# A channel mixer whose up-projection takes seven half-depth products per gate and value block, with the down-projection as a stage of its own

### What does this kernel compute?

```python
D_MODEL = 1024; SEQ = 1024; DEC_BATCH = 8; DEC_SEQ = 8; D_FF = 3 * D_MODEL; FFN_CONV_W = 3
...
    x = x + jnp.einsum('btd,de->bte', g_a * y_a + g_b * y_b, lp['w_out'])
    h2 = rms_norm(x, lp['norm_ffn'])
    up = jnp.einsum('btd,df->btf', h2, lp['w_up'])
    up_c, new_ffn_buf = causal_dwconv(up, ffn_buf, lp['ffn_conv_w'], lp['ffn_conv_b'])
    act = jax.nn.gelu(up_c[..., :D_FF]) * up_c[..., D_FF:]
    x = x + jnp.einsum('btf,fd->btd', act, lp['w_down'])
...
y_prompt = rms_norm(yp, norm_final)
```

### What was edited?

Gate and value block are handled as a pair, with the depth cut into two halves of 512 and the tokens into two pieces (2x256 and 2x288 columns, each piece's two halves the columns of a 2x2 block product). With A the weights (A11, A12: gate; A21, A22: value) and B the tokens, seven products in place of eight give the four blocks of the result. Weight sums S1 to S4 are made on GpSimd for each pair; token sums T1 to T4 once. Some products accumulate on one another in PSUM, so ScalarE copies partial sums out ("snaps") before the next product goes on. The four results are put together in `U` by VectorE (`parts`) and ScalarE (`corner`); convolution and gelu then work on all 1088 columns at once. Activations go out to HBM. The down-projection follows as three passes over the token tiles, each of which reads all of `w_down` and its activations again; `x2` is also kept in HBM. The part that filled the stage before (`first_unit`) goes; a high and low split of the tokens there becomes a plain copy.

```diff
-            def first_unit(cc, ks):
...
+P1, P2, P6, P5, P7, P3, P4 = range(7)
+PRODUCTS = [("A11", "B11", "u", True), ("A12", "B21", "w", True), ("S2", "T2", "u", False), ("S1", "T1", "v", True),
+            ("S3", "T3", "u", False), ("S4", "B22", "v", False), ("A22", "T4", "u", False)]
+NP = DFF // 128
+PN = (256, 288)
+DT = 3
...
         @block.tensor
+            def product(n, i, p):
...
+                elif i == P1:
+                    pe.wait_ge(la_done, n)
+                    pe.wait_ge(c21_done, 2 * (n - 1) + p + 1)
...
+                if i == P6:
+                    pe.wait_ge(snap_done, cnt(n, SNAP1, p))
+                if i == P7:
+                    pe.wait_ge(snap_done, cnt(n, SNAP2, p))
+                if i == P3:
+                    pe.wait_ge(snap_done, cnt(n, SNAP5, p))
+                if i == P4:
+                    pe.wait_ge(c_done, cnt(n, C22, p))
+                    pe.wait_ge(lv_done, n + 1)
+                for k in range(4):
+                    for j, (w, x) in enumerate(((wh, xh), (wh, xl), (wl, xh))):
+                        l_ = pe.matmul(ps[:, BANK[bank] + p, 0:PN[p]], w[:, k, :], x[:, k, :],
...
+            def body(n):
+                for p in range(2):
+                    for i in range(7):
+                        product(n, i, p)
+                    if p == 0 and not first(n):
...
+                        turn_states(n - 1, 6)
+            all_pairs(pe, body)
...
+                for r in range(DT):
+                    pe.wait_ge(dlo_done, block_count(g, it, r))
+                    pe.wait_ge(alo_done, block_count(g, it, r))
...
+                            l_ = rows(g, q, hf, r, begins, end_of(g, it, r))
...
+                    l_.then_inc(dn_done, 1)
...
+            for g in range(3):
+                all_blocks(pe, g, down)
         @block.sync
+            def load_down(g, it, r):
...
+                    sp.wait_ge(dn_done, block_count(g, it, r) - DT)
...
+                sp.dma_start(d_raw[r][:, :], w_dn[:, bass.ds(f, 1), :].rearrange("p a n -> p (a n)"))\
+                  .then_inc(d_in[r], 16)
...
+                    sp.dma_start(a_raw[r][:, :], row[:, 384 * g:384 * (g + 1)]).then_inc(d_in[r], 16)
         @block.scalar
+                snap(n, SNAP1, 0)
+                tap(n - 1, 1)
+                gelu(n - 1)
+                snap(n, SNAP2, 0)
+                high_value(n)
+                snap(n, SNAP5, 0)
+                corner(n, 0)
...
+                tap(n, 0)
+                corner(n, 1)
         @block.vector
+                conv(n - 1, 1)
+                states(n - 1)
+                prepare(n)
+                dve.wait_ge(prm_done, n + 1)
+                parts(n, C11, 0)
+                parts(n, C22, 0)
+                multiply(n - 1)
...
+                conv(n, 0)
         @block.gpsimd
+                else:
+                    low_value(n)
+                if not last_(n):
+                    sums(n + 1)
+                    for name in ("S2", "S1", "S3", "S4"):
+                        low_sum(n + 1, name)
```

More of the change, by code:

```diff
@@ L2165, in _ @@
                .then_inc(mdlo_done, 1)
[L2166 to L2172, removed]
+            for t in range(4, 7):
+                norm(t)
             residual(NT - 1)
             norm(7)
-            low(5)
             norm(8)
[L2177 to L2181, removed]
-                              ALU.subtract)
@@ new lines, with first, last_, third @@
+RAW_AT = {("T2", 0): 86016}
+DT = 3
+DGROUP_BANKS = [(2, 3, 6, 7, 0, 1), (4, 5, 2, 3, 6, 7), (0, 1, 4, 5, 2, 3)]
+D_TILES = [0, 1, 2, 3, 4, 5, NT - 1, 6, 7]
+D_NORMS = [0, 1, 2, 3, 4, 5, 6, NT - 1, 7]
+def first(n):
+    return isinstance(n, int) and n == 0
+def last_(n):
+    return isinstance(n, int) and n == NP - 1
+def third(n):
+    return not (isinstance(n, int) and n < 2)
+def upc(n, i, p):
+    return 14 * n + 7 * p + i + 1
+def cnt(n, j, p):
+    return 6 * n + 3 * p + j + 1
+def quarter_of(ht, name, p):
+    n, k, x = PN[p], 4 * (int(name[1]) - 1), int(name[2]) - 1
+    return ht[:, k:k + 4, POFF[p] + n * x:POFF[p] + n * (x + 1)]
@@ L2204, in mixer @@
[L2204 to L2214, removed]
@@ new lines, in mixer @@
+    fold = sb("y_fold", [128, NS], F32, 222592)
+    Y = [sb("f_yg", [128, NY], F32, 0), sb("f_yv", [128, NY], F32, 4416)]
+    st_rows = sb("f_st_rows", [2 * NST, 128], F32, 8832)
+    x2r = [sb(f"y_x2_{u}", [128, D], F32, 9344 + 4096 * u) for u in range(3)]
+    gain = sb("y_gain", [128, D], F32, 21632)
+    junk = sb("y_junk", [128, D], F32, 25728)
+    w_at = (34816, 43008, 126976)
+    d_hi = [sb(f"d_hi{u}", [128, D], F32R, w_at[u]) for u in range(3)]
+    d_lo = [sb(f"d_lo{u}", [128, D], F32R, w_at[u] + 4096) for u in range(3)]
@@ new lines, in mixer @@
+    d_raw = [sb(f"d_raw{u}", [128, D], F32, w_at[u] + 4096) for u in range(3)]
+    a_slot = [sb(f"d_a{u}", [128, 768], F32R, 136192 + 3072 * u) for u in range(3)]
+    a_raw = [sb(f"d_araw{u}", [128, 384], F32, 136192 + 3072 * u + 1536) for u in range(3)]
+    yn = [sb(f"y_yn{u}", [128, D], F32, 51200 + 4096 * u) for u in range(3)]
+    eps = c.eps
+    prm_in = sem("u_prm_in")
+    prm_done = sem("prm_done")
+    rg_in = sem("u_rg_in")
+    rv_in = sem("rv_in")
+    ta_done = sem("u_ta_done")
@@ new lines, in mixer @@
+    gl_done = sem("gl_done")
+    av_done = sem("av_done")
+    act_out = sem("act_out")
+    stc_done = sem("f_stc_done")
+    st_t = sem("f_st_t")
+    str_done = sem("f_str_done")
+    st_out = sem("f_st_out")
+    d_in = [sem(f"d_in{u}") for u in range(3)]
+    dhi_done = sem("dhi_done")
+    dlo_done = sem("dlo_done")
+    ahi_done = sem("ahi_done")
+    alo_done = sem("alo_done")
+    dn_done = sem("dn_done")
+    td_done = sem("td_done")
+    add_done = sem("add_done")
+    x2_in = [sem(f"x2_in{u}") for u in range(3)]
@@ L2256, in mixer @@
+    settled = sem("st_settled")
+    pe_settled = sem("pe_settled")
     w_dn = ins["w_down"].rearrange("o (k p) n -> p (o k) n", p=128)
[L2260 to L2272, removed]
@@ L2296, in wait_before, with all_pairs, all_blocks @@
-    def wait_before(eng, semaphore, f, per, i, back):
-        if not (first(f) and i - back < 0):
-            eng.wait_ge(semaphore, per * f + i - back + 1)
+    yp, ys = flat(outs["y_prompt"]), flat(outs["y_sample"])
+    def all_pairs(eng, body):
+        body(0)
+        body(1)
+        with eng.Fori(2, NP - 1) as n:
+            body(n)
+        body(NP - 1)
+    def all_blocks(eng, g, body):
+        body(g, 0)
+        body(g, 1)
+        with eng.Fori(2, NP // DT - 1) as it:
+            body(g, it)
+        body(g, NP // DT - 1)
@@ new lines, in block_count, with end_of, gate_raw, value_raw @@
+    def block_count(g, it, r):
+        return NP * g + DT * it + r + 1
+    def end_of(g, it, r):
+        return isinstance(it, int) and it == NP // DT - 1 and r == DT - 1
+    def gate_raw(n):
+        return c.f_raw[:, 0, :, :] if first(n) else rG
+    def value_raw(n):
+        return c.f_raw[:, 1, :, :] if first(n) else rV
+    def sum_raw(n, name):
+        return c.s_raw[name] if first(n) else sT[:, S_SLOT[name], :, :]
+    def weights_of(n, name):
+        if name in ("A11", "A12"):
+            h_, l_ = (c.f_whi0, c.f_wlo0) if first(n) else (hA, lA)
+            k = slice(0, 4) if name == "A11" else slice(4, 8)
+            return h_[:, k, :], l_[:, k, :]
+        if name == "A22":
+            return hV, lV
+        return hS[:, S_SLOT[name], :, :], lS[:, S_SLOT[name], :, :]
@@ new lines, in final_rows, with store_states @@
+    def final_rows(i):
+        t = D_NORMS[i]
+        return ps[0:NS, 6:8, :].rearrange("p a n -> p (a n)") if t == NT - 1 else x2r[D_TILES.index(t) % 3][:, :]
+    def store_states(eng, n):
+        eng.wait_ge(str_done, n + 1)
+        eng.sem_inc(settled, 1)
+        for i in range(2):
+            col = 128 * n + DFF * i
+            at = NST * i
+            eng.dma_start(flat(outs["ffn_conv_prompt"])[:, bass.ds(col, 128)], st_rows[at:at + 2, :])\
+               .then_inc(st_out, 16)
+            eng.dma_start(flat(outs["ffn_conv_sample"])[:, bass.ds(col, 128)], st_rows[at + 2:at + NST, :])\
+               .then_inc(st_out, 16)
@@ L2360, in _, with down @@
+            all_pairs(sp, body)
+            store_act(NP - 1)
+            def down(g, it):
+                if not (g == 0 and isinstance(it, int) and it == 0):
+                    for r in range(DT):
+                        load_down(g, it, r)
+                    if g == 0 and isinstance(it, int) and it == 1:
+                        store_states(sp, NP - 1)
+            for g in range(3):
+                all_blocks(sp, g, down)
+            for i in range(NT - 3, NT):
                 sp.wait_ge(yn_done, i + 1)
-                if t < NT - 1:
-                    sp.dma_start(yp[128 * t:128 * (t + 1), :], yn[i % 3]).then_inc(y_out[i % 3], 16)
+                if D_NORMS[i] < NT - 1:
+                    t = D_NORMS[i]
```

(259 more changed lines are left out.)

814 lines of the change are left out of this document (408 added, 406 removed).

### Where does the old version spend its time?

How to read it: one execution, slowest core, us unless ns; L and a number is a source line. 1 busy time by engine, 2 the same in 40 slices (tenths; PEclk the granted TensorE clock), 3 DMA queues, 4 the chain that set the end, 5 groups by cost and what they waited for, 6 DMA issues and landing times. The chain is left out here.

```text
span 1936.0 us, 37599 instructions
## 1 busy us (share of the span) xinstructions
PE 1887.3 (97%) x13112; PEld 1712.6 (88%) x13112; DVE 1278.9 (66%) x2835; ACT 868.7 (45%) x1686; POOL 43.7 (2%) x78
## 2 busy tenths in 40 slices
PE   6999999999999999979999999999999999999998
PEld 6999999999999999956665999989898999999896
DVE  6776767676767676875544774748475665748476
ACT  6766657575757474743343431313031322314033
POOL 0000000000000000031100000000000000000000
PEclk9999999999999999989999999999999999999999
DMA  6421211111212122399994220202021111102012
GB/s 200 154 63 50 66 50 59 54 54 52 63 46 64 45 60 72 134 343 370 377 347 164 66 65 24 77 11 77 11 66 33 55 44 45 55 23 76 11 46 105
DMA packets 166409, 182.86 MB, mean 94 GB/s; under 512 B 9542, under 2 KB 138534, under 8 KB 166294
## 3 DMA queue, kind: packets, MB, share of 16 engines
q1 hardware_dynamic: 165081, 180.66, 28.3%
q10 hardware_dynamic: 1212, 0.81, 0.1%
HBM read 162.49 MB, written 24.20 MB: 96 GB/s over the span
## 5 line engine op out<-in xcount | busy, mean ns | idle before, releaser
L1298 PE MATMUL ps<-h_hi,w_hi 128*128 128x384 f32 (+1 forms) x1152 | 386.6, 336 | 5.0 <-DVEq L1013 3.4
L1298 PE MATMUL ps<-h_hi,w_lo 128*128 128x384 f32 (+1 forms) x1152 | 376.5, 327 | 0.0
L1298 PE MATMUL ps<-h_lo,w_hi 128*128 128x384 f32 (+1 forms) x1152 | 376.4, 327 | 0.0
L2432 PE MATMUL ps<-h_hi,f_w_hi 128*128 128x320 f32 (+1 forms) x1136 | 370.7, 326 | 0.8 <-PEq L1587 0.8
L2432 PE MATMUL ps<-h_hi,f_w_lo 128*128 128x320 f32 (+1 forms) x1136 | 370.4, 326 | 0.0
L2432 PE MATMUL ps<-h_lo,f_w_hi 128*128 128x320 f32 (+1 forms) x1136 | 370.2, 326 | 0.0
L2511 ACT ACTIVATE yc<-ps,f_prm 128x384 f32<-128x384 f32 x144 | 93.3, 653 | 556.6 <-PE ps L2432 382.8
L2412 PE MATMUL ps<-d_hi,act 128*128 128x512 f32 x816 | 257.1, 390 | 0.5 <-issue 0.5
L1298 PEld LDWEIGHTS ps<-h_hi,w_hi 128*128 128x128 f32 x1152 | 217.2, 189 | 9.0 <-issue 4.0
L1298 PEld LDWEIGHTS ps<-h_lo,w_hi 128*128 128x128 f32 x1152 | 217.1, 188 | 0.6
L1298 PEld LDWEIGHTS ps<-h_hi,w_lo 128*128 128x128 f32 x1152 | 216.8, 188 | 0.0
(11 more groups left out here) (320 smaller groups left out, 2894.0 us busy)
## 6 DMA issues: line engine op xcount, KB each, us to landing
k<-in_cache_k SPq DMA_DIRECT2D x64, 512.0 KB, 6.5
vr<-in_cache_v SPq DMA_DIRECT2D x60, 512.0 KB, 6.4
w_raw<-in_w_in SPq DMA_DIRECT2D x48, 512.0 KB, 3.9
f_raw<-in_w_up SPq DMA_DIRECT2D x48, 512.0 KB, 3.9
f_raw<-in_w_down SPq DMA_DIRECT2D x24, 512.0 KB, 3.7
bias<-bias_tiles_dram SPq DMA_DIRECT2D x8, 576.0 KB, 3.8
merged_dram<-mg SPq DMA_DIRECT2D x8, 544.0 KB, 2.7
wo_raw<-in_w_out SPq DMA_DIRECT2D x8, 512.0 KB, 5.8
```

The lines of the kernel that those rows point to most:

```text
L1298: last_ = pe.matmul(bank(s)[:, 0:n], w[:, W_SLOT[g], k, :], x[:, k, off:off + n], start=(k == 0 and i == 0), stop=(k == KT - 1 and i == 2))
L2432: l_ = pe.matmul(ps[:, e % 6, 0:n], w[:, p, k, :], x[:, k, off:off + n], start=(k == 0 and i == 0), stop=(k == KT - 1 and i == 2))
```

### How fast was the old version?

| what | value |
|---|---|
| time, median of 3 runs | 1938.87 us (1938.74 to 1942.5) |
| the profiled execution's span | 1936.0 us |
| its PE, DVE, ACT, POOL busy | 97%, 66%, 45%, 2% |
| mixer, 1600 to 1800 us: PE, DVE, ACT busy | 200.00, 132.02, 55.49 us of 200, granted clock 1.00 |
| first mixer matmul of the stage itself; last one | starts at 1080.17 us; at 1928.24 us |
| one split of 128x1024 float32: ACT high part, DVE low part | 1.05 us, 1.22 us |
| POOL low part of 128x1024 | 2.38 to 2.74 us |
| DVE product with scalar and sum, 128x1024 from on-chip memory | 1.29 us |
| HBM traffic | 162.49 MB read, 24.20 MB written |

### What did the forecast say?

The prediction took TensorE to bound the mixer, by the distance of matmul starts. About 59 us saved less 33 us coming back gave about 26 us less: 1912 us, range 1892 to 1944.

### Faster or slower?

Run time went up by 1.7%.

The changed kernel takes 1974.3 us (median of four runs, 1971.24 to 1977.91), the kernel before 1939.82 us beside it. The ratio is 1.0173, with a 95% interval of 1.0157 to 1.019: slower by 1.7%. The profiled execution of the changed kernel has a span of 1969.4 us; that of before had 1936.0.

The account below looks back on a forecast made before the run.

Parts of the forecast that it names:

- Its gain: Matmuls of the 24 pairs: from 23.7 to 21.2 us a pair, about 59 us less in all.
- 33 us to come back: Sum of the losses allowed in all stages against the 59 us gained, leaving about 26 us.
- 15 us allowed: Down stage: 10 us for slots loaded late, short in the last pass, and 5 for the changes of pass.
- nearly even: Down stage: two blocks, 8.2 us, must hide a slot's load of about 4.7 us, splits of 1.05, 1.22, 0.55 and handovers.
- 5 allowed: Down stage: 5 us lost at the changes of pass.
- 10 allowed: Down stage: 10 us for slot loads and splits that two blocks barely hide, short in the last pass's shorter blocks.
- The rival that the stage is bound by what the DMA engines bring: Six-slot run's rival: 704 KB per 4.1 us block limits the down stage; it stays above 312 us, the time above 1962.
- 7 us allowed: Steady pairs: 3 us for the states' transposes, 4 us in all for VectorE's part that the seventh product waits for.
- 0.3 us early: Steady pair: VectorE's part for the seventh product, behind four convolution passes of about 1.4 us, arrives 0.3 us before needed.
- way to the other side: Slot's round takes 10 us instead of 8.2, steady pairs wait 1 us for VectorE or GpSimd: some 70 back, about 1955.
- 8 us allowed: First pair: every token form split, thirteen low parts of 1.22 us and more on VectorE; 8 us of waiting.
- 3 us net allowed: Stage before: first_unit's 8.3 us of work comes back, a shorter end of that stage returns perhaps 5; 3 us net.

### Why was the prediction wrong?

The forecast was 1912 us with a range to 1944, that is 26 us faster; the measured time is 1974.3 us, 34 us slower. Its gain was right: 59 us fewer by the distance of matmul starts, and the changed kernel's matmuls follow each other at 119 and 133 ns, as forecast. What failed is the other side of the sum. It allowed 33 us to come back; 96 us did.

Two causes of about equal size made the kernel slower. One is that three slots starve TensorE in the down stage: with six slots, all loaded ahead of the last pair's store, the kernel took 1940.57 us, 34 us less. The other is that GpSimd's new work and VectorE hold each other up, for which the sum had no term: with GpSimd's operations cut to 2 columns the kernel took 22 us less in one run (cut in the 23 later pairs) and 9 us less in another (cut in the first pair).

**The down stage: 15 us allowed, 41 lost. This is the largest loss of one stage.** The forecast said that a slot's round of load and splits and the two blocks that must hide it were "nearly even". In the steady middle that held: TensorE had no gap from 1660 to 1740 us. The two places where the forecast did expect gaps came near its size: at the two changes of pass, where the additions to `x2` come between, TensorE was idle for 4.6 us (5 allowed), and in the last pass, whose blocks are shorter, for 13.0 us (10 allowed). What failed is what the sum left out. At the stage's start SyncE's queue put the next loads behind the last pair's store, and TensorE stood idle for 6.8 us. With 2.2 us elsewhere the gaps are 26.6 us. At five of them the granted clock fell to half for 3.4 to 6.8 us, 23.9 us in all, which the sum had no term for; TensorE was busy for some 17 us of that, so about 9 us were lost by it (an estimate from its busy time at half clock). The remaining 5 us were not taken apart. With six slots instead of three, and all six first loads ahead of that store, the stage took 294 us instead of 323.8, and the kernel 1940.57 us, level with before (ratio 1.0006, 0.9996 to 1.0016). With three slots and only the loads moved ahead of the store it took 1965.4 us, 9 us less than the 1974.3; the rest of the gain comes with the number of slots. The rival that the stage is bound by what the DMA engines bring fell: they brought 193 GB/s with six slots and 175 with three.

**The steady pairs: 7 us allowed, 3 of them for the states' transposes; 25 lost in 23 pairs.** The forecast counted VectorE's operations up to the sum that the seventh product waits for and found it 0.3 us early. Each operation was costed as if it ran alone. In fact the first convolution pass took 2.04 us instead of 1.37, and a copy of 2 columns 1.27 us instead of 0.17, each under a GpSimd operation; TensorE was idle for 0.71 us per pair and lost 0.96. With GpSimd's operations of these pairs cut to 2 columns the wait went, a pair took 21.4 us instead of 22.35 on average, and the kernel 1952.0 us. The forecast named a wait for "VectorE or GpSimd" as its way to the other side, but gave the two of them no term for each other. A sign of that was in the trace of the kernel before, where a VectorE low part beside GpSimd's took 3.32 us instead of 1.22:

```profile
837.21 7.98 POOL L1605 TENSOR_TENSOR wo_lo<-wo_raw,wo_hi 128x1024 fp32r<-128x1024 f32 x3 [11.52 <-ACT wo_hi L1927]
837.34 3.32 DVE L2088 TENSOR_TENSOR wo_lo<-wo_raw,wo_hi 128x1024 fp32r<-128x1024 f32 x1 [0.72 <-ACT wo_hi L1927]
```

The Trainium skill, page "SBUF — State Buffer", section "Who interferes with whom", has this as a lock: a VectorE instruction with two inputs in SBUF contends with a GpSimd instruction that reads SBUF, whoever comes first holds the shared ports for the whole instruction, and a VectorE instruction with at most one input from there, outside its two-port modes, does not contend. The trace agrees: most splits with both inputs on chip took 2.12 to 3.67 us instead of 1.22, and the sum that reads one of its inputs from PSUM kept its 0.41 us. The delayed copy ended with the GpSimd operation, to 0.03 us; it has one input, so by that section it contends only in a two-port mode, and no row shows its mode.

**The first pair: 8 us allowed, 22 lost.** The same step failed: thirteen splits were counted at 1.22 us and more, and ten of them took 2.1 to 3.7. With GpSimd's work of this pair cut to 2 columns the pair took 33.4 us instead of 43.1. The other 12 us stayed: 5.8 us in which TensorE waited for splits, and some 6 in which it was busy at a lower clock (0.80 on average). What brings the clock down there was not tested.

**The end of the stage before: 3 us net allowed, about 8 lost.** The forecast had the stage's end move forward by 5 us when its filler work left. It did not: the first matmul of the mixer started at 1080.45 us against 1080.17. The trace shows GpSimd and VectorE in each other's way here too. GpSimd now makes the first weight sums in this place, from 1050.65 to 1057.49 us, and four VectorE operations beside it took 1.74, 1.63, 2.28 and 1.75 us; the same four took 0.69, 0.69, 1.28 and 0.68 in the kernel before. The first of the four before, then the first of the four after and what TensorE did behind the last:

```profile
1051.27 0.69 DVE L2160 TENSOR_TENSOR s_oT<-s_oT,gb_new 128x512 f32<-128x512 f32 x1
...
1050.75 1.74 DVE L2155 TENSOR_TENSOR s_oT<-s_oT,gb_new 128x512 f32<-128x512 f32 x1
...
1058.09 0.69 PE L1830 MATMUL ps<-wo_hi,m_hi 128*64 128x512 f32 x1 [5.95 <-DVE m_lo L2159]
```

TensorE waited 6.0 us for the last of the four instead of 1.9, and then ran at half clock until 1063.3 us, its matmuls of 512 columns 0.43 us apart instead of 0.23. No run took these sums away, so their share of the 8 us is read from the trace and not tested.

The forecast's way to the other side, a starved slot and a wait in each pair, was near in kind and at 1955 us too small. That the losses add up is shown by one kernel with six slots and with GpSimd's operations cut both in the first pair and from the third pair on: it took 1907.65 us, a ratio to before of 0.9832 (0.9815 to 0.9848).

### What carries over to other kernels?

When matmuls are taken away from a kernel that TensorE bounds, the slack of every other engine shrinks too; count the supply at the start, at each change of pass and in the shortest block as well as in the steady middle, and add what the lower clock takes behind each gap (some 9 us here, beside 27 us of gaps). Cost VectorE and GpSimd together where both read operands on chip: in this kernel a split took up to three times its own time, and a copy of 2 columns seven times. And read a queue in its order: a load behind a store waits for all that the store waits for.

### What did the runs show of the hardware?

GpSimd and VectorE delayed each other: a GpSimd operation of 512 columns took 1.29 us with VectorE idle and 2.4 us in the first pair, while VectorE's splits there took 2.31 us instead of 1.22. TensorE kept a distance of 119 ns at 256 columns and 133 at 288 with new weights for each matmul, though a load of weights has some 190 ns in the trace, so the loads ran beside the matmuls. In the down stage the granted clock fell to 0.5 five times, for 3.4 to 6.8 us, in or just behind gaps of 1.9 to 6.8 us; three gaps of 1.1 to 2.7 us left it at 1.00. The matmuls of the first pair at a clock of 0.5 started 0.21 us apart instead of 0.12. Six slots, which took most gaps away, brought the stage's clock from 0.96 to 0.99.
